# Value products of two query tiles in one visit, four buffers of transposed probabilities

**Trace summary.** How to read it: one execution, slowest core, us unless ns; L and a number is a source line. 1 busy time by engine, 2 the same in 40 slices (tenths; PEclk the granted TensorE clock), 3 DMA queues, 4 the chain that set the end, 5 groups by cost and what they waited for, 6 DMA issues and landing times.

```text
span 2619.6 us, 48019 instructions
## 1 busy us (share of the span) xinstructions
PE 2563.5 (98%) x19425; PEld 2510.8 (96%) x19425; DVE 1793.5 (68%) x2364; ACT 1127.3 (43%) x1666; POOL 221.6 (8%) x321
## 2 busy tenths in 40 slices
PE   6999999999999999999999999999999999999998
PEld 6888999999899999999999999999999999999998
DVE  7776544444543598888888888878888888887522
ACT  4555444444511265555555555333333333335321
POOL 0100212211100001000000001110000000000000
PEclk8999999999999999999999999999999999999999
DMA  5311222222332235555555555996466546322331
GB/s 174 121 56 49 87 80 84 80 91 81 119 95 85 73 142 195 194 189 192 192 192 192 192 188 197 348 328 201 120 223 221 164 147 218 101 64 98 100 108 51
DMA packets 222459, 381.80 MB, mean 146 GB/s; under 512 B 17712, under 2 KB 153648, under 8 KB 220336
## 3 DMA queue, kind: packets, MB, share of 16 engines
q1 hardware_dynamic: 181936, 211.40, 25.7%
q0 software_dynamic: 38992, 166.42, 17.1%
q10 hardware_dynamic: 1328, 1.05, 0.1%
HBM read 293.14 MB, written 85.66 MB: 145 GB/s over the span
## 4 chain that ended last, share of the span: by engine, by line
PE 88%; DVE 5%; DMA 2%; SPq 2%; ACT 1%; issue 1%; ACTq 0%; POOL 0%; DVEq 0%; POOLq 0%
PE tile L700 34%; PE tile L621 31%; PE misc L700 14%; PE misc L621 2%; PE misc L914 2%; PE misc L893 1%; SPq L587 1%; DMA raw<-in_w 1%; DVE w_lo L1576 1%; PE misc L859 1%; PE misc L858 1%; DVE acc L1666 1%; DVE acc L1664 1%; DVE x_lo L1673 0%; ACT w_hi L1091 0%
## 5 line engine op out<-in xcount | busy, mean ns | idle before, releaser
L1091 ACT ACTIVATE o_hi<-raw 128x1024 fp32r<-128x1024 f32 x427 | 451.9, 1060 | 687.2 <-PE tile L700 232.6
L2043 DVE TENSOR_TENSOR o_lo<-raw,o_hi 128x1024 fp32r<-128x1024 f32 x427 | 522.4, 1224 | 178.5 <-ACT o_hi L1091 177.4
L621 PE MATMUL tile<-x_hi,w_hi 128*128 128x288 f32 (+1 forms) x2144 | 490.2, 307 | 6.9 <-ACT pe_c L1091 3.0
L621 PE MATMUL tile<-x_hi,w_lo 128*128 128x288 f32 (+1 forms) x2144 | 470.3, 297 | 0.0
L621 PE MATMUL tile<-x_lo,w_hi 128*128 128x288 f32 (+1 forms) x2144 | 468.9, 297 | 0.0
L700 PE MATMUL misc<-dop,o_hi 128*128 128x288 f32 x2048 | 412.9, 296 | 2.9 <-DVE acc L2101 2.9
L700 PE MATMUL tile<-t_r,o_hi 128*128 128x288 f32 x1856 | 370.2, 295 | 0.6 <-DVE c_two L2081 0.6
L621 PEld LDWEIGHTS tile<-x_hi,w_hi 128*128 128x128 f32 (+1 forms) x2144 | 344.2, 189 | 23.2 <-issue 14.6
L621 PEld LDWEIGHTS tile<-x_hi,w_lo 128*128 128x128 f32 (+1 forms) x2144 | 347.8, 189 | 1.3
L621 PEld LDWEIGHTS tile<-x_lo,w_hi 128*128 128x128 f32 (+1 forms) x2144 | 347.6, 189 | 1.3
L700 PEld LDWEIGHTS misc<-dop,o_hi 128*128 128x128 f32 x2048 | 328.2, 188 | 4.3 <-issue 4.2
(11 more groups left out here) (278 smaller groups left out, 3710.4 us busy)
## 6 DMA issues: line engine op xcount, KB each, us to landing
w_raw<-in_w SPq DMA_DIRECT2D x150, 512.0 KB, 3.7
raw<-in_w SPq DMA_DIRECT2D x512, 128.0 KB, 2.8
dop<-hid_operands POOLq DMA_DIRECT2D x56, 1152.0 KB, 8.4
raw<-in_w SPq DMA_DIRECT2D x116, 512.0 KB, 4.5
hid_operands<-x_hi POOLq DMA_DIRECT2D x29, 1008.0 KB, 5.0
hid_operands<-x_lo POOLq DMA_DIRECT2D x29, 1008.0 KB, 7.0
h_rows<-acc POOLq DMA_DIRECT2D x8, 1152.0 KB, 5.7
acc<-h_rows POOLq DMA_DIRECT2D x6, 1152.0 KB, 8.4
```

The source lines that it names most:

```text
L621: ins = nc.tensor.matmul(dst[:, h, :], w, x[:, h * HALF:(h + 1) * HALF], start=first and a == 0, stop=last and a == 2)
L1091: return nc.scalar.activation(out, in_, func, scale=scale)
L2043: V.tensor_tensor(o_lo[g % 3][:, :], raw[n % 2][SOURCE[s]][:, :], o_hi[g % 3][:, :], ALU.subtract)\
```

**Starting point.**

- time, median of 3 runs: 2618.56 us (2618.08 to 2620.43)
- the profiled execution's own time: 2621.29 us
- its span: 2619.6 us
- TensorE (PE) busy, whole span: 2563.5 us (98%)
- VectorE (DVE) busy: 1793.5 us (68%)
- ScalarE (ACT) busy: 1127.3 us (43%)
- TensorE in 112 to 305 us (sliding window): busy 184.58 of 193.00 us, granted clock 1.00
- TensorE in 335 to 690 us (forgetting): busy 352.32 of 355.00 us, granted clock 1.00
- value products (L914): 768 of them: 288 sliding-window, 480 forgetting
- chain that ended last: TensorE 88%, VectorE 5%, DMA 2%, ScalarE 1%

**Computes.**

```python
def sink_attention(q, k, v, mask, sinks):           # sliding window
    s = jnp.einsum("bnqhgd,bnkhd->bnhgqk", q, k) * ATTN_SCALE
    s = jnp.where(mask[:, :, None, None], s, -jnp.inf)
    m = jnp.maximum(jnp.max(s, axis=-1, keepdims=True), sink)
    e = jnp.exp(s - m)
    p = e / (jnp.sum(e, axis=-1, keepdims=True) + jnp.exp(sink - m))
    return jnp.einsum("bnhgqk,bnkhd->bnqhgd", p, v)

def fox_attention(q, k, v, f_q, f_k, pos_q, pos_k): # forgetting
    s = jnp.einsum("bqhd,bkhd->bhqk", q, k) * ATTN_SCALE
    s = s + jnp.swapaxes(f_q, 1, 2)[..., :, None] - jnp.swapaxes(f_k, 1, 2)[..., None, :]
    s = jnp.where(pos_k[None, :] <= pos_q[:, None], s, -jnp.inf)
    return jnp.einsum("bhqk,bkhd->bqhd", jax.nn.softmax(s, axis=-1), v)

h = LN1(alpha * h + concat(oA, oB) @ w_o)
h = LN2(alpha * h + relu(h @ w_up)**2 @ w_down)
h = h + sigmoid(h @ w_pg + b_pg) * (p @ w_pe)
```

**Patch.** The value products of query tiles 0 and 1 are both made in slot 7, those of tiles 2 and 3 both in slot 11, those of tile 4 in slot 13 as before. The buffers of transposed probabilities become four per kind of attention in place of two, and ScalarE's wait for a buffer follows: the copies of the first four steps of a pair wait for the value products of the pair before, copy `s` from 4 on for those of step `s - 4`. To make room, `s_pt` and `c_v` (the cached values) move to another part of SBUF.

```diff
+VALUES_AT = {7: (0, 1), 11: (2, 3), 13: (4,)}
...
         s_p = sb("s_p", [128, 4, 2 * 128 + 1], f32, spare)
-        s_pt = sb("s_pt", [128, 2, 256], f32, spare)
         spare.close()
-        f_pt = sb("f_pt", [128, 2, 512], f32, spare)
-        c_v = sb("c_v", [128, 4, 128], f32, spare)
+        f_pt = sb("f_pt", [128, 4, 512], f32, spare)
...
+        s_pt = sb("s_pt", [128, 4, 256], f32, swa)
...
+        c_v = sb("c_v", [128, 4, 128], f32, fox)
+        sb("fox_pad", [128, 288], f32, fox)
...
-                if j >= 5 and j % 2 == 1:
-                    s = j - 4
-                    qt = step_of(s)[1]
-                    pe.wait_ge(turn_out, lin(g0 + s + 2, i, dg))
+                for qt in VALUES_AT.get(j, ()):
+                    pe.wait_ge(turn_out, lin(g0 + 2 * qt + 3, i, dg))
...
-                                                   pt[0:keys, head, width * k:width * k + width],
+                                                   pt[0:keys, (2 * qt + head) % 4, width * k:width * k + width],
...
-                    act.wait_ge(weighed, lin(g0 + s + 1, i, dg))
+                    act.wait_ge(weighed, lin(g0 + (2 if s < 4 else s - 1), i, dg))
                     width = turn_width(kind, qt)
-                    copy(pt[:, s % 2, 0:width], turn_ps[:, 0:width]).then_inc(turn_out, 1)
+                    copy(pt[:, s % 4, 0:width], turn_ps[:, 0:width]).then_inc(turn_out, 1)
```

**Outcome.** The kernel needs nearly the same time, 0.32% more.

The change made the kernel slower: 2627.36 us, median of 7 runs (2623.52 to 2631.06), against 2618.1 us (2617.62 to 2620.43, 7 runs) before. The ratio of the times is 1.0032, 95% interval 1.0021 to 1.0043, about 8 us.

What follows compares the result with a forecast made beforehand. The prediction took TensorE to bound both attention stages; savings of 5.3 us (forgetting) and 2.1 us (sliding window) sum to 7.4 us, plus perhaps half a microsecond from the buffers, giving 2610.5 us, range 2607 to 2614.5.

Steps and rivals of the forecast that it cites:

- A visit's fixed cost: Both attention stages: each visit saved is worth 0.33 us on TensorE, 0.15 plus 0.18; 32 visits make 10.6 us.
- over 2 us of projection work between slots, enough to hide the copy: Forgetting stage: projections between slots hide the copy of the probabilities, so its 16 saved visits give all of 5.3 us.
- I take 0.2 us of each 0.33 as given back: Sliding-window stage: transposes behind removed visits wait for the copy, so 16 visits give 0.13 us each, 2.1 us.
- The strongest way to the other side: Sliding-window stage: longer visits delay copies and exponentials, waits grow 14.4 us against 10.6 gained, near 2622 us; chance slower 0.03.
- The fourfold buffers: Two slots per pair: ScalarE's copies no longer wait for the value products, worth perhaps half a microsecond more.

**Why the prediction was wrong.**

- **The main cause.** A visit is a slot's value products, made in one go. Of the two visits removed per pair, slot 9's in the forgetting stage and both in the sliding-window stage stood in stretches whose length other engines' queues set, so TensorE got little or none of their time back; their products moved into slots where TensorE does set the time, and count there. Only slot 5's visit in the forgetting stage was a true saving. In the forgetting stage the stretch from the transposes of slot 9 to those of slot 11 took 6.98 us with the visit of query tile 2 and 6.99 us without it, while the 12 products that were moved made slot 11's visit 1.68 us instead of 1.02. With that one visit put back, seven pairs took 362.3 us against the change's 366.8; with 1.29 us of ScalarE's work moved out of the stretch instead, it took 6.04 us, seven pairs 360.3 us, and the kernel 2618.0 us. In the sliding-window stage the three visits took 2.4 us more than five visits with the same buffers (183.9 against 181.5 us from the start of the second pair to the first transposes of values, which open the forgetting stage).

- **A visit's fixed cost (0.33 us: 0.15 ahead of its products and 0.18 in the projections behind it) was right.** Merging the first two tiles alone saved 0.34 us per forgetting pair (364.7 to 362.3 us over seven). The Trainium skill, page "TensorEngine Tiling (Array Packing)", section "Tiling Modes", says that changing the tiling mode drains the engine; the trace agrees, with these 0.15 and 0.18 us around value products in 128x64 tiles that stand between transposes and projections in full ones. Whether the drain makes up all of it, no run separates.

- **The step that failed first: "over 2 us of projection work between slots, enough to hide the copy" in the forgetting stage.** It looked at the copy alone (0.6 us), not at what stands ahead of it on ScalarE. Between the copies of slots 9 and 10 that engine also copies and rounds the next pair's keys: 0.65, 1.39 and 1.29 us. Nor did it look at VectorE, whose rounding of weights (1.23 us) and maximum stand ahead of ScalarE's exponential in the same stretch. A sign was in the trace before: the chain of waits already had a gap of 0.12 us ahead of the fifth tile's transposes, in spite of the visit. The Trainium skill, page "Perfetto Trace Analysis", section "Tensor Engine Instruction (MATMUL, LD_WEIGHTS)", notes that ScalarE and VectorE work strictly first in, first out; the timeline here agrees, with the copy starting as the 1.29 us rounding ends, 2.5 us after the transposes that it copies. Per pair: 0.34 gained in slot 5, 0.64 lost in slots 9 to 11, 0.3 us slower where 0.66 faster was forecast; seven pairs 2.1 us slower where 4.6 faster was forecast.

- **The second, in the sliding-window stage: "I take 0.2 us of each 0.33 as given back".** The wait seen (0.28 us) was taken for the size of what could be lost, but a visit's products were free there as well, and stopped being so. From slot 5 to slot 7 the transposes stand 3.50 us apart without the visit and 3.62 with it; from slot 9 to slot 11, 2.78 and 2.93. So the two removals give 0.12 and 0.15 us, and the moved products take 0.22 and 0.44 in the visits that they joined. A pair became 0.38 us slower, 23.18 to 23.56 us, where 0.26 faster was forecast. With VectorE's rotary work cut short the sign turned: 22.74 us with three visits, 22.94 with five. The first merge then gave all of its 0.34 us; the second still lost 0.14, to a copy that waits behind an exponential and this for a maximum just made.

- **The strongest way to the other side** was named as longer visits delaying the copies behind them in the sliding-window stage, by 14.4 us in all. The time did end on that side, but not so: TensorE's waits there grew by 4.6 us (5.3 to 9.9), and they stand ahead of the merged visits (0.26 us in slot 7, 0.43 us in slot 10), in the stretches that the removed visits used to fill.

- **The fourfold buffers** were to be worth half a microsecond, for ScalarE's copies no longer waiting for the value products. With merged visits ScalarE's wait stayed (10.5 us, 8 times, in the sliding-window stage before and after); with five visits it went, and that stage was 1.3 us shorter. The whole kernel with buffers and five visits was 0.13% faster (0.04 to 0.23%), 3.4 us; that the other 2 us are the buffers' doing was not shown.

- **What the traces account for.** Of the 6.2 us between the two profiled spans, the seven forgetting pairs give 2.1, the last pair 0.9 (36.1 to 37.0 us from the last transposes of values to the last value product) and the sliding-window pairs from the second on 1.1 (2.4 lost by the visits, 1.3 gained with the buffers). Of the rest 2.4 us lie behind attention (0.2 were gained up to the second pair), in stretches that the change doesn't touch, and in which the granted clock differs from run to run; that the change brings more of these was not shown. The kernel with the forgetting part alone (ratio 1.0008) and the full change (1.0032) differ by about 6 us, where the traces show 2.4 to 3. The rest goes with the granted clock: it averaged 0.9904 over the 7 runs of the change and 0.9919 over the 10 of the forgetting part alone, and among these ten a run whose clock was lower by 0.001 was about 2 us longer. Why the clock was lower stays open.

**What to carry to other kernels.**

Before a piece of work is taken from the busiest engine, look whether the stretch around it is that engine's or another's: measure from the wait before it to the wait behind it, and ask which queue fills that time end to end. Work that stands inside another engine's chain can be free, and moved to a stretch that the busy engine sets it costs its full length, as the 12 products here did (0.66 us). An engine at 98% over the span can have idle time in just the slots that matter.

**What the runs showed of the hardware that was not expected.**

Stretches of low granted clock fall in different places in runs of the same code. The windows of TensorE in the closing stage, whose code the change leaves alone (stretch, its length, PE busy with instructions, granted clock, DMA share, GB/s), before:

```profile
2400.00:2404.00 4.00, 1.66 (x13) 1.00 0.34 98
2404.00:2408.00 4.00, 3.31 (x15) 0.57 0.16 46
2408.00:2412.00 4.00, 4.00 (x32) 1.00 0.37 124
```

and after:

```profile
2404.00:2408.00 4.00, 2.42 (x19) 1.00 0.21 34
2408.00:2412.00 4.00, 2.55 (x11) 0.60 0.27 103
2412.00:2416.00 4.00, 4.00 (x20) 0.55 0.40 131
```

In both TensorE idles first (1.66 and 2.42 us busy of 4.00) and the granted clock falls near 0.5, the 1.2 GHz level; before, TensorE makes 32 instructions in the second window after the idle one, after it makes 20. At clock 1.00 (32 in 4.00 us) those 12 instructions take 1.5 us. So two profiles differ by over a microsecond in code that the change leaves alone, as much as some effects sought here; single pairs and stretches at clock 1.00 told them apart where the spans did not.
